# Recurrent stage: the inverse's second orientation by a VectorE transpose of 32x32 blocks at levels 1 to 5

## The diff under test

At levels 2 to 5 the product `t1 * X` and its masked merge into `X` go away. Instead, after the merge into `XT`, VectorE transposes `XT` into `X` in blocks of 32x32; up to level 5 all that is not zero lies in the 32x32 blocks on the diagonal. At level 1 the same transpose takes the place of the masked merge into `X`, and stands after `mrb` in VectorE's order. GpSimd no longer puts the identity into `X`, and the six masks of `X` are no longer built. The bank pair that holds the decay product `ab` is free after `mab`, not after `x1`.

```diff
--- before.py
+++ after.py
@@ -557,7 +557,7 @@
         st_in = sb("r_st_in", [DH, HEADS, DH])
         io_st = sb("r_io_st", [DH, HEADS, DH])
         masks_f = sb("r_masks_f", [P, P])
-        mask = sb("r_mask", [P, 2, LEVELS, C], I32)
+        mask = sb("r_mask", [P, LEVELS, C], I32)
         earlier = sb("r_earlier", [P, 2, C])
         later = sb("r_later", [P, C])
         eye = sb("r_eye", [P, C])
@@ -568,7 +568,7 @@
         masks_ready = sem("r_masks_ready")
         last_kept = sem("r_last_kept")
         prepared = sem("r_prepared")
-        MASKS = 2 * LEVELS + 2
+        MASKS = LEVELS + 2
         cleared = sem("r_cleared")
         pool_held, held, pe_held = sem("r_pool_held"), sem("r_held"), sem("r_pe_held")
         state_pe, state_dve, state_dma = sem("r_state_pe"), sem("r_state_dve"), sem("r_state_dma")
@@ -579,11 +579,11 @@
         pre_uses = [("l", (0,), ("act", "l")),
                     ("k", (1,), ("act", "k")), ("zw", (2,), ("act", "ld")), ("za", (3,), ("act", "a")),
                     ("zg", (2,), ("act", "g")), ("ss", (3,), ("act", "nrm")), ("r", (1,), ("act", "r")),
-                    ("v", (0,), ("act", "v")), ("ab", (2, 3), ("dve", "x1")), ("b", (0, 1), ("dve", "mrb")),
+                    ("v", (0,), ("act", "v")), ("ab", (2, 3), ("dve", "mab")), ("b", (0, 1), ("dve", "mrb")),
                     ("kk", (2, 3), ("dve", "mk")), ("kT", (0,), ("act", "kT")), ("bT", (1,), ("act", "bT")), ("vT", (0,), ("act", "vT")), ("akv", (0, 1), ("act", "akv"))]
         in_hand = []
         for n in range(2, LEVELS + 1):
-            in_hand += [(f"t{n}", (0, 1), ("act", f"t{n}")), (f"u{n}", (2, 3), ("dve", f"x{n}" if n < LEVELS else f"xT{n}"))]
+            in_hand += [(f"t{n}", (0, 1), ("act", f"t{n}")), (f"u{n}", (2, 3), ("dve", f"xT{n}"))]
         for c in (0, 1):
             in_hand += [(f"rhs{c}", (0, 1), ("dve", f"rhs{c}")), (f"y{c}", () if c else (2, 3), ("dve", "y")),
                         (f"sa{c}", (0,), ("act", f"sa{c}")), (f"st{c}", (1,), ("dve", f"st{c}")), (f"w{c}", (), None)]
@@ -594,7 +594,7 @@
         act = Steps(sem("r_act_steps"), [f"t{n}" for n in range(2, LEVELS + 1)] + ["sa0", "sa1", "y"])
         pdve = Steps(sem("r_pre_dve_steps"), [
             "dl", "xl", "dk", "xk", "kkr", "sq", "scan", "mid0", "mid1", "nmax", "rn", "kk", "ka1", "ka2", "kf", "beta",
-            "hop", "dr", "xr", "A", "B", "K", "R", "mab", "x1", "xT1", "mrb", "dv", "xv", "mk"])
+            "hop", "dr", "xr", "A", "B", "K", "R", "mab", "xT1", "mrb", "x1", "dv", "xv", "mk"])
         dve = Steps(sem("r_dve_steps"), [f"{k}{n}" for n in range(2, LEVELS + 1) for k in ("xT", "x")
                                          if not (k == "x" and n == LEVELS)]
                     + ["sb0", "rhs0", "st0", "sb1", "rhs1", "st1", "y", "fin"])
@@ -602,7 +602,7 @@
         bonus_pe, bonus_dve = Steps(sem("r_bonus_pe_steps"), ["bs"]), Steps(sem("r_bonus_dve_steps"), ["rk1", "rk2", "bv"])
         tail_pe, tail_act = Steps(sem("r_tail_pe_steps"), ["mean", "var"]), Steps(sem("r_tail_act_steps"), ["std"])
         tail = Steps(sem("r_tail_steps"), ["yc", "ysq", "var", "rstd", "y1", "y2", "y3", "y4", "out"])
-        pool = Steps(sem("r_pool_steps"), ["roll", "X", "XT"])
+        pool = Steps(sem("r_pool_steps"), ["roll", "XT"])
         PARTS = {"l": (12, 14), "k": (4, 8), "v": (8, 12), "r": (0, 4)}
 
         def emptied(uses, engines, step, t):
@@ -710,24 +710,22 @@
         def _(eng):
             pool.begin(eng)
             n = 0
-            for turned in (0, 1):
-                for level in range(LEVELS):
-                    s = 1 << level
-                    if n:
-                        eng.wait_ge(prepared, n)
-                    eng.memset(masks_f[:, :], 0.0).then_inc(masks_ready, 1)
-                    eng.wait_ge(masks_ready, 5 * n + 1)
-                    cols = masks_f[:, :].rearrange("p (b h i) -> p b h i", h=2, i=s)[:, :, turned, :]
-                    nb = P // (2 * s)
-                    eng.memset(cols, 1.0).then_inc(masks_ready, 1)
-                    eng.wait_ge(masks_ready, 5 * n + 2)
-                    low = 0 if turned else s
-                    eng.affine_select(out=cols, in_=cols, compare_op=ALU.is_ge, fill=0.0, base=-low,
-                                      pattern=[[-2 * s, nb], [0, s]], channel_multiplier=1).then_inc(masks_ready, 1)
-                    eng.wait_ge(masks_ready, 5 * n + 3)
-                    eng.affine_select(out=cols, in_=cols, compare_op=ALU.is_ge, fill=0.0, base=low + s - 1,
-                                      pattern=[[2 * s, nb], [0, s]], channel_multiplier=-1).then_inc(masks_ready, 2)
-                    n += 1
+            for level in range(LEVELS):
+                s = 1 << level
+                if n:
+                    eng.wait_ge(prepared, n)
+                eng.memset(masks_f[:, :], 0.0).then_inc(masks_ready, 1)
+                eng.wait_ge(masks_ready, 5 * n + 1)
+                cols = masks_f[:, :].rearrange("p (b h i) -> p b h i", h=2, i=s)[:, :, 1, :]
+                nb = P // (2 * s)
+                eng.memset(cols, 1.0).then_inc(masks_ready, 1)
+                eng.wait_ge(masks_ready, 5 * n + 2)
+                eng.affine_select(out=cols, in_=cols, compare_op=ALU.is_ge, fill=0.0, base=0,
+                                  pattern=[[-2 * s, nb], [0, s]], channel_multiplier=1).then_inc(masks_ready, 1)
+                eng.wait_ge(masks_ready, 5 * n + 3)
+                eng.affine_select(out=cols, in_=cols, compare_op=ALU.is_ge, fill=0.0, base=s - 1,
+                                  pattern=[[2 * s, nb], [0, s]], channel_multiplier=-1).then_inc(masks_ready, 2)
+                n += 1
 
             def roll(u):
                 eng.wait_ge(*pdve.after("xv", u - 1))
@@ -750,7 +748,6 @@
 
             def prepare(u, slot, j):
                 roll(u)
-                identity(u, "X", X, f"u{LEVELS}")
                 identity(u, "XT", XT, "sa1")
 
             def tile(t, slot, j, first=False, following=True):
@@ -906,18 +903,12 @@
             def products(t, n):
                 free(f"u{n}", t)
                 eng.wait_ge(*act.after(f"t{n}", t))
-                if n > 2:
-                    eng.wait_ge(*dve.after(f"x{n - 1}", t))
+                eng.wait_ge(*(dve.after(f"x{n - 1}", t) if n > 2 else pdve.after("x1", t)))
                 hold(eng, pe_held)
                 lo = C // 2 if n == LEVELS else 0
                 for e, c, p in CROSSED:
                     h = half_of(c)
                     mm = eng.matmul(CB[h, e, p * C + lo:(p + 1) * C], X[h, e, p, :], t1[h, e, p, lo:C], start=True, stop=True)
-                if n < LEVELS:
-                    for e, c, p in CROSSED:
-                        h = half_of(c)
-                        at = 4 * C + p * C
-                        mm = eng.matmul(CB[h, e, at:at + C], t1[h, e, p, :], X[h, e, p, :], start=True, stop=True)
                 mm.then_inc(*pe.done(f"u{n}"))
 
             def from_state(t, s, c):
@@ -1220,11 +1211,10 @@
         @block.vector
         def _(eng):
             n = 0
-            for turned in (0, 1):
-                for level in range(LEVELS):
-                    eng.wait_ge(masks_ready, 5 * (n + 1))
-                    eng.tensor_tensor(mask[:, turned, level, :], masks_f[:, 0:C], masks_f[:, C:P], ALU.add).then_inc(prepared, 1)
-                    n += 1
+            for level in range(LEVELS):
+                eng.wait_ge(masks_ready, 5 * (n + 1))
+                eng.tensor_tensor(mask[:, level, :], masks_f[:, 0:C], masks_f[:, C:P], ALU.add).then_inc(prepared, 1)
+                n += 1
             eng.wait_ge(keep["constants_ready"], keep["constants"])
             eng.tensor_tensor(eye[:, :], keep["ident"][:, 0:C], keep["ident"][:, C:P], ALU.add).then_inc(eye_made, 1)
             for c in (0, 1):
@@ -1345,6 +1335,12 @@
                 eng.wait_ge(*act.after("y", t))
                 put(dve, "y", t, eng.tensor_tensor(by_banks(y[:, :, :]), CB[:, :, 0:4 * C], by_banks(y[:, :, :]), ALU.add))
 
+            def transposed(after, done):
+
+                eng.wait_ge(*after)
+                eng.transpose(X[:, :, :, :].rearrange("p e a t -> p (e a t)"),
+                              XT[:, :, :, :].rearrange("p e a t -> p (e a t)")).then_inc(*done)
+
             def masked(u, t=None):
                 def each(m):
                     return m.unsqueeze(1).unsqueeze(1).broadcast_to([P, 2, PAIRS, C])
@@ -1357,15 +1353,13 @@
 
                 eng.wait_ge(*pre.after("ab", u))
                 eng.tensor_tensor(mab[:, :, :, :], eight(PB), each(later[:, :]), ALU.mult).then_inc(*pdve.done("mab"))
-                eng.wait_ge(*pool.after("X", u))
-                hold(eng, held)
-                eng.copy_predicated(X[:, :, :, :], each(mask[:, 0, 0, :]), eight(PB)).then_inc(*pdve.done("x1"))
                 b = PA[:, :, :].rearrange("p e (a x) -> p (e a) x", a=PAIRS)
                 eng.wait_ge(*pre.after("b", u))
```

(7 more changed lines are left out.)

## The computation

```python
def rwkv_scan(S0, r, w, k, v, kk, a):
    def step(S, inp):
        r_t, w_t, k_t, v_t, kk_t, a_t = inp
        sa = jnp.einsum('bhvk,bhk->bhv', S, -kk_t)
        S = (S * w_t[:, :, None, :] + sa[..., None] * (kk_t * a_t)[:, :, None, :]
             + v_t[..., None] * k_t[:, :, None, :])
        return S, jnp.einsum('bhvk,bhk->bhv', S, r_t)
```

## The kernel as it stood

| | |
|---|---|
| median of 3 runs | 3705.18 us (3701.43 to 3705.31) |
| span of the profiled execution | 3700.9 us, mean granted clock 0.980 |
| whole kernel, busy | PE 3555.2, DVE 1617.1, ACT 964.3, POOL 230.0 us |
| one tile of the recurrent stage (1008.9 to 1069.0, 60.1 us) | PE 59.81, DVE 42.37, ACT 20.66, POOL 2.37 us busy, clock 1.00 |
| the stage, 580 to 1590 | PE 991.8, DVE 701.1 us busy of 1010, clock 1.00 |
| masks built before the first tile | first memset 529.51, last mask done 549.64 |
| VectorE idle before the merge at levels 3, 4, 5 of one tile | 5.29, 5.00, 2.63 us, released by the products |

### Profiler output for the unedited kernel

The page is one execution under the profiler, slowest core; times in us unless marked ns, Lnnn a source line. Parts: engine busy times, 40 slices in busy tenths (PEclk is TensorE's granted clock), DMA queues, the critical chain, the costliest instruction groups (busy, mean ns, idle before and its releaser), DMA issues. The chain is left out here.

```text
span 3700.9 us, 76830 instructions
## 1 busy us (share of the span) xinstructions
PE 3555.2 (96%) x30173; PEld 2171.1 (59%) x30174; DVE 1617.1 (44%) x3567; ACT 964.3 (26%) x1798; POOL 230.0 (6%) x350
## 2 busy tenths in 40 slices
PE   9999979999999999979999999969999999999998
PEld 5555558989898988855555655543333333333333
DVE  1222226676767676757777435551111111111118
ACT  3333323333333333235555401110000000000003
POOL 0000010000000000011110000000000000000006
PEclk9999999999999999989999999979999999999999
DMA  6222230000000000021011532246667567643437
GB/s 231 77 79 87 81 86 8 11 19 11 19 11 19 11 19 11 14 89 57 13 50 58 183 105 86 98 160 255 249 249 288 206 264 284 266 181 140 161 115 299
DMA packets 146575, 430.56 MB, mean 116 GB/s; under 512 B 30712, under 2 KB 78976, under 8 KB 134016
## 3 DMA queue, kind: packets, MB, share of 16 engines
q1 hardware_dynamic: 127776, 359.27, 26.3%
q0 software_dynamic: 11616, 42.21, 3.2%
q10 hardware_dynamic: 6912, 25.17, 1.8%
HBM read 750.99 MB, written 78.27 MB: 224 GB/s over the span
## 5 line engine op out<-in xcount | busy, mean ns | idle before, releaser
L794 PE MATMUL rp_pa<-r_xT,w_rwkv 128*128 128x128 f32 x3808 | 479.4, 280 | 10.9 <-DMA r_xT<-scratch_xT 10.9
L307 PE MATMUL fp<-f_w,f_xT 128*128 128x411 f32 (+1 forms) x1360 | 483.9, 511 | 2.2 <-ACT f_xT L374 2.2
L794 PEld LDWEIGHTS rp_pa<-r_xT,w_rwkv 128*128 128x128 f32 x3808 | 445.6, 192 | 38.1 <-issue 27.0
L307 PEld LDWEIGHTS fp<-f_w,f_xT 128*128 128x128 f32 x1360 | 253.8, 191 | 199.8 <-issue 197.2
L2960 PE MATMUL e_H<-rows_in,e_xT 128*64 128x512 f32 x768 | 345.3, 603 | 15.0 <-DMA rows_in<-in_moe_w 13.3
L2961 PE MATMUL e_H<-fy,e_xT 128*64 x768 | 345.2, 603 | 0.0
L2979 PE MATMUL e_Y<-e_w,e_gT 128*64 128x512 f32 x768 | 339.8, 595 | 1.0 <-DMA e_w<-in_moe_w 1.0
L2980 PE MATMUL e_Y<-e_w,e_gT 128*64 x768 | 339.8, 595 | 0.0
L2961 PE MATMUL e_H<-e_w,e_xT 128*64 x768 | 339.8, 595 | 0.0
L2960 PE MATMUL e_H<-shared,e_xT 128*64 128x512 f32 x768 | 339.8, 595 | 0.0
L2960 PEld LDWEIGHTS e_H<-rows_in,e_xT 128*64 128x64 f32 x768 | 106.5, 139 | 232.0 <-issue 212.2
(11 more groups left out here) (443 smaller groups left out, 5562.6 us busy)
## 6 DMA issues: line engine op xcount, KB each, us to landing
e_w<-in_moe_w SPq DMA_DIRECT2D x144, 2048.0 KB
fy<-in_moe_w SPq DMA_DIRECT2D x48, 2048.0 KB
rows_in<-in_moe_w SPq DMA_DIRECT2D x48, 2048.0 KB
shared<-in_moe_w SPq DMA_DIRECT2D x48, 2048.0 KB
scratch_ypad<-e_y ACTq DMA_DIRECT2D x48, 512.0 KB, 2.6
scratch_xT<-f_xT SPq DMA_DIRECT2D x17, 512.0 KB, 5.3
r_xT<-scratch_xT SPq DMA_DIRECT2D x17, 512.0 KB, 3.8
scratch_h<-m_h SPq DMA_DIRECT2D x17, 512.0 KB, 2.6
```

Source lines behind the costliest of these rows:

```text
L307: mm = eng.matmul(A[n][:, 0:width], xT[:, t % 2, k, :], w[:, k, CUTS[n]:CUTS[n + 1]], start=(k == 0), stop=(k == KD - 1))
L794: mm = eng.matmul(pre_bank(bank)[:, f * P:(f + 1) * P], w[:, d, (i + f) * P:(i + f + 1) * P], xT[:, slot, d, :], start=(d == 0), stop=(d = ...
```

## Measured

Faster: a run takes 1.4% less time than it did.

The changed kernel took 3652.89 us (median of 4, 3647.41 to 3654.54) against 3704.95 us: a ratio of 0.9856, 95% interval 0.9843 to 0.987. It is 52.1 us faster, inside the stated range of 3626 to 3666 and 12 us short of the forecast gain.

What follows compares the result with a forecast made beforehand. The prediction took TensorE to bound the recurrent stage, unless a VectorE chain takes over. It summed 58 us over 17 tiles and 7 us at the stage's start to 65 us saved: 3641 us, range 3626 to 3666.

Steps and rivals of the forecast that it cites:

- TensorE's time at levels 3 to 5: Recurrent stage, levels 3 to 5: removing the third product's 32 matmuls saves 0.95 us each, 2.85 us a tile.
- The transpose's price: VectorE's transposes replacing 0.72 us merges: estimated at 0.7 us each from other 128x512 operations.
- its place off the path at levels 2 to 5: VectorE's transposes end during the projections that fill TensorE, off the path even at twice 0.7 us.
- the strongest rival of the forecast: 4-byte transposes near 5.5 us, before r_mk and at level 5, add 4.4 us a tile: 3773 us; slower's chance 0.04.
- the gain of 0.55 us at level 2: Level 2, where VectorE takes over: its work up to r_mk stays as long, so only about 0.55 us is gained.
- The forecast's 3.4 us a tile: Levels 2 to 5 together: the gain per tile, 58 us over 17 tiles.
- The start of the stage: TensorE's idle time behind GpSimd's twelve masks: six end 10 us earlier and free nearly all of it, 7 us.

## Review

### Why the prediction was right on the side and the range, and 12 us off in size

**The main cause is TensorE's time at levels 3 to 5.** The kernel was bound by TensorE in the recurrent stage, as forecast, and the change took from it the third product, 32 matmuls, at each of the levels 2 to 5. The stretch of 60.1 us that was read as one tile (59.8 us busy) is 1.6 us short of one: a steady tile was 61.71 us, with TensorE busy for 61.1 us of it. The forecast gain was figured from the products and not from this length, so nothing hangs on it. A steady tile went from 61.71 to 58.98 us. With the third product alone put back at levels 3 to 5, its results unread, it was 61.77 us again, and the kernel took 3696.3 us in place of 3652.9 us. So the 32 matmuls of a level were worth 0.93 us where 0.95 us were forecast, and the three levels 2.79 us a tile in place of 2.85 us. Over the stage's tiles the whole change gave 45 us, where these three levels alone were to give 48.5 us.

**The transpose's price was right, and its place off the path at levels 2 to 5 too.** It was estimated at 0.7 us from other 128x512 operations, and took 0.711 us (median of 85), as long as the masked merge that it replaced (0.715 us at levels 2 to 5). The Trainium skill, "Vector Engine (DVE) Microarchitecture Reference", section 3.8, says that the transpose mode keeps up one element per cycle and lane. By that rule it should take as long as a pass that moves one element per cycle; the trace agrees in so far as the transpose took 0.711 us beside 0.692 us for VectorE's f32 copies of 128x512 from PSUM, the same 512 elements a lane. No run here counts elements a cycle. A second transpose at each of the levels 2 to 5 left the steady tile at 58.97 us. So the strongest rival of the forecast, a transpose of 4-byte elements that takes 5.5 us, did not come about.

**The step that failed is the gain of 0.55 us at level 2.** The forecast saw rightly that VectorE takes over there, and then said that its work up to the product that makes `mk` stays as long. The operations stay as many, but their dependences differ. The old masked merge into `X` read the decay product `ab`, which was there early, and ran while VectorE would have waited for the next one, `b`. The transpose reads `XT`, which needs `b`. VectorE now waits 0.61 us for `b` and does the transpose afterwards, so that `mk` starts 6.57 us after the first product of the decays and not 5.97 us, and the mean product on TensorE, which now waits for it, starts at 7.85 us. Before, it had started at 7.80 us without a wait, held by TensorE's own queue. TensorE spends the freed time waiting: 0.60 us at this product and 0.32 and 0.16 us before it, where a steady tile before the change had one wait of 0.37 us. Three runs show it. With the third product put back at level 2 alone, unread, nothing changed (3652.0 us, 58.97 us a tile). With one more transpose at level 1 the tile grew by 0.59 us. With the masked merge put back at level 1, and the transposes kept at levels 2 to 5, the tile shrank by 0.60 us to 58.38 us, and the kernel took 3637.7 us, 71 us less than the kernel before on the same chip, a ratio of 0.981 and not 0.9856. The forecast's 3.4 us a tile is what that kernel gains (61.71 - 58.38 = 3.33 us). That run also put back GpSimd's identity and the later freeing of the bank pair; the run with one more transpose touched neither, so it is the transpose that costs. The term was worth 9.4 us in the sum and came to nothing.

**The start of the stage gave what was forecast, and a little more.** TensorE had waited 7.48 us behind GpSimd's twelve masks. With six, it goes on at once; from its first projection to the first `mab` of the stage 8.1 us were saved, where 7 us were forecast. With twelve masks built again, that stretch was back at 42.2 us (42.4 before, 34.3 after). It varies between executions: the other kernels with six masks took 33.0 to 34.0 us.

The terms by the traces: 43.0 us in the 16 periods, 2.0 us in the last tile, 8.1 us at the start, 53.1 us in all beside a forecast of 65 us. The timed difference is 52.1 us. Level 2 accounts for 9.4 of the missing 12 us. The rest is 3.5 us less from levels 3 to 5 and the last tiles, and 1.1 us more at the start. Part of that rest is chance of the execution: the period before the last tile took 63.55 us before and 63.19 us in the changed kernel, so it gave 0.36 us where a steady one gave 2.73 us. In the kernel with a second transpose at levels 2 to 5, whose TensorE does the same work, it took 60.88 us. In both traces TensorE stops in this period for 1.0 to 1.3 us for no reason that the profile shows; in the changed kernel the granted clock fell to a mean of 0.70 in the four microseconds after it, in the other it stayed at 1.00. With twelve masks the same fall came (0.57 after a stop of 1.8 us, a period of 62.96 us). Why the clock fell in two of these traces and not in the others no run isolated.

### What to carry to other kernels

When an operation is exchanged for another of the same length on an engine that is close to the path, compare what the two read, not how long they are: one that could fill a wait and one that has to follow it differed here by nearly the whole operation, 0.60 of 0.71 us a tile. Where TensorE is the bound, moving a product's work to an engine with idle time was worth the product's own time (0.93 us) at each level where TensorE did not come to wait for that engine, and nothing at the level where it did; go through the places one by one. One form can be kept where the new one falls on the chain: here the old merge at level 1 with transposes at the others was the best of the kernels run, 3637.7 us.

### What the runs showed of the hardware

TensorE's clock was lower after its idle time at the start of the stage. Busy times and the granted clock (PEclk) before, in stretches of the start:

```profile
core 0: us, PE busy (x) PEld busy (x) DVE busy (x) ACT busy (x) POOL busy (x), PEclk, DMA share, GB/s
...
546.00:554.00 8.00, 0.52 (x6) 0.36 (x5) 3.28 (x16) 0.92 (x4) 3.58 (x13) 0.81 0.35 136
554.00:560.00 6.00, 4.72 (x26) 3.94 (x27) 5.27 (x13) 3.88 (x10) 0.00 (x0) 0.50 0.00 1
```

The same stretches after:

```profile
546.00:554.00 8.00, 6.12 (x46) 4.61 (x45) 5.21 (x14) 4.56 (x12) 0.00 (x0) 0.90 0.57 225
554.00:560.00 6.00, 6.00 (x48) 6.00 (x47) 5.36 (x5) 1.07 (x2) 0.00 (x0) 0.85 0.00 0
```

Before, TensorE was nearly idle from 546 to 554 us (0.52 us busy), and in the six microseconds after that the granted clock was 0.50, the lower of its two levels (1.2 GHz). The first low-rank product took 0.55 us, and 0.37 us after the change. The run with twelve masks, where TensorE waited 7.83 us, shows the same: 0.50 from 554 to 560 us. With the wait gone the mean was 0.85 in the same stretch; a shorter fall stays (0.60 and 0.55 in the two microseconds from 552 and from 554), after 548 to 552 us, in which TensorE was busy for 2.29 of 4 us. The whole way from the first projection to the first `r_mab`, before and then after:

```profile
533.70:576.10 42.40, 33.60 (x282) 31.89 (x282) 21.87 (x53) 9.50 (x20) 11.73 (x43) 0.84 0.30 69
```

```profile
535.60:569.90 34.30, 32.35 (x282) 30.62 (x282) 20.29 (x47) 9.62 (x20) 4.34 (x18) 0.90 0.37 86
```

The same 282 matmuls kept TensorE busy 1.25 us longer before, at a mean granted clock of 0.84 in place of 0.90, and it was idle for 8.80 us in place of 1.95 us. So the gap cost more than its own length here: of the 8.1 us that the start gave, 6.85 us are idle time and 1.25 us busy time at the lower clock.
